# Twelve units' transposes moved from TensorE to DMA, and one early x load moved to another queue

### What does this kernel compute?

```python
def reference(x, c, w_ada, b_ada, norm_gain, w_in, q_gain, k_gain, sink, w_s, b_s, w_out):
    cond = jax.nn.silu(c)                                # x is (2, 8192, 1024) float32
    for l in range(2):
        ada = cond @ w_ada[l] + b_ada[l]
        shift, scale, gate = jnp.split(ada, 3, axis=-1)
        h = _rms(x) * norm_gain[l]
        h = h * (1.0 + scale[:, None, :]) + shift[:, None, :]
        proj = h @ w_in[l]                               # 1024 x 2816
        q, k, v, g_attn, u, v_gm, g_gm = jnp.split(proj, splits, axis=-1)
        attn = _windowed_gqa(q, k, v, q_gain[l], k_gain[l], sink[l])   # +-128 tokens, 8 heads, 2 kv heads
        gm = _chunked_gmlp(u, v_gm, w_s[l], b_s[l])                    # chunks of 128 tokens
        y = jnp.concatenate([attn * jax.nn.silu(g_attn), gm * jax.nn.silu(g_gm)], axis=-1)
        x = x + gate[:, None, :] * (y @ w_out[l])
    return x
```

### What does the change do?

The units 5 to 9 and 13 to 19 (23 blocks) are no longer transposed by TensorE. SyncE issues one transposing DMA per block, from `xr` straight into `hT`, as soon as VectorE has written `xr` and the users of that `hT` buffer are done; VectorE's modulation keeps its place in the order and works in place on `hT`. The other units keep the TensorE path. Apart from this, unit 4's x is loaded by GpSimd's queue, ahead of `Wout`, instead of SyncE's queue; SyncE's load of the second layer's gate bias waits until `Wout` has landed; and in step 1 ScalarE squares unit 4 after pair 1's first six `prob` activations instead of between the gates.

```diff
-    early = (2, 3)
+    by_dma = [n.u for n in units if 5 <= n.u <= 9 or n.u >= 13]
+    early = (2, 3, 4)
...
+    def turned(n):
+        if n.u in by_dma:
+            return d_tr, sum(16 * m.n for m in units[:n.u + 1] if m.u in by_dma)
+        return s_tr, pe_turns(n)
... TensorE, step(g)
-            if turns:
+            if turns and turns[-1].u not in by_dma:
                 turn(turns[-1], 0, bC)
...
-            if turns:
+            if turns and turns[-1].u not in by_dma:
                 turn(turns[-1], 1, bC)
... ScalarE square() and VectorE normed()
-                ac.wait_ge(s_tr, 2 * n.u)
+                for m in units[max(n.u - 2, 0):n.u]:
+                    ac.wait_ge(*turned(m))
... ScalarE, second(1)
             gate_gmlp(a, 0, bD)
-            square(norms[0])
             gate_gmlp(a, 1, bB)
             prob(a, 0, 1, 0)
             v_square(a, 0, bA)
...
             prob(a, 0, 1, 2)
+            square(norms[0])
             scale(norms[0])
... VectorE, modulate()
-            ve.wait_ge(s_tr, 2 * n.u + hf + 1)
+            if n.u in by_dma:
+                ve.wait_ge(*turned(n))
+            else:
+                ve.wait_ge(s_tr, pe_turns(n) - 1 + hf)
...
+                    to = hT[n.u % 3][:, kc, i0 * 128:i1 * 128]
                     x = nc.vector.tensor_scalar(
-                        out=hT[n.u % 3][:, kc, i0 * 128:i1 * 128], in0=tb[:, c * 256 + i0 * 128:c * 256 + i1 * 128],
+                        out=to, in0=to if n.u in by_dma else tb[:, c * 256 + i0 * 128:c * 256 + i1 * 128],
... GpSimd's queue, start
         nc.gpsimd.dma_start(out=spare[:], in_=gate0_d[:, 6:8]...).then_inc(d_gate0[1], 16)
+        load_x(units[4])
         load_wout(0)
... SyncE's queue
+        def turn(n):
+            m = units[n.u - 3]
+            sy.wait_ge(s_vv, m.u + 1)
+            if m.pair:
+                sy.wait_ge(s_vg, 2 * m.pair.g + 2)
+                sy.wait_ge(s_u, 2 * m.pair.g + 2)
+            for i in range(n.n):
+                sy.wait_ge(s_xr, n.before + i + 1)
+                nc.sync.dma_start_transpose(out=hT[n.u % 3][:, :, i * 128:(i + 1) * 128], in_=xr[i][:]
+                                            ).then_inc(d_tr, 16)
...
         for l in range(DEPTH):
+            if l:
+                sy.wait_ge(d_wo[1], 16)
             nc.sync.dma_start(out=gate_bc[:, l, :], in_=bada_gate_d[l].partition_broadcast(128)
                               ).then_inc(d_gbias[l], 16)
-        for i in range(2):
-            load_x(units[4], i)
         for g in range(NPAIR):
             prev, a, b = at_step(g)
+            for n in turn_at(g):
+                if n.u in by_dma:
+                    turn(n)
             store(prev, 1)
             refill(prev)
```

More of the change, by code:

```diff
@@ L194, in build_program @@
     d_st = [[sem(f"d_st{s}_{i}") for i in range(2)] for s in range(4)]
-    d_xe = [[sem(f"d_xe{u}_{i}") for i in range(2)] for u in (2, 3)]
+    d_xe = [[sem(f"d_xe{u}_{i}") for i in range(2)] for u in (2, 3, 4)]
     d_xh = sem("d_xh")
@@ L220, in build_program @@
     s_out, s_om, s_oa = sem("s_out"), sem("s_om"), sem("s_oa")
-    early = (2, 3)
+    by_dma = [n.u for n in units if 5 <= n.u <= 9 or n.u >= 13]
+    d_tr = sem("d_tr")
+    early = (2, 3, 4)
     groups = []
@@ L247, in at_step, with pe_turns @@
         return p[0], p[1], p[2] if g else None
+    def pe_turns(n):
+        return sum(2 for m in units[:n.u + 1] if m.u not in by_dma)
+    def turned(n):
+        if n.u in by_dma:
+            return d_tr, sum(16 * m.n for m in units[:n.u + 1] if m.u in by_dma)
+        return s_tr, pe_turns(n)
     def kslot(n, i):
@@ L982, in normed @@
                 ve.wait_ge(s_ms, gi + 1)
-                ve.wait_ge(s_tr, 2 * n.u)
+                for m in units[max(n.u - 2, 0):n.u]:
+                    ve.wait_ge(*turned(m))
                 nc.vector.tensor_scalar(out=xr[i][:], in0=x_buf(n, i)[0][:], scalar1=msb[gi % 2][:, j:j + 1],
```

### Where does the old version spend its time?

The page is one execution under the profiler, slowest core; times in us unless marked ns, Lnnn a source line. Parts: engine busy times, 40 slices in busy tenths (PEclk is TensorE's granted clock), DMA queues, the critical chain, the costliest instruction groups (busy, mean ns, idle before and its releaser), DMA issues.

```text
span 684.8 us, 14616 instructions; the slowest of 8 cores (678.9 to 684.8 us)
## 1 busy us (share of the span) xinstructions
PE 615.9 (90%) x5045; PEld 431.9 (63%) x5045; DVE 438.6 (64%) x769; ACT 402.0 (59%) x762; POOL 128.6 (19%) x160
## 2 busy tenths in 40 slices
PE   0169883998999999999999999999999999999994
PEld 0157462565676767676767776767676767676751
DVE  0284251775757577777677876767676767676664
ACT  2126663455666657675667775757575757575650
POOL 6024010221213030202021323020202020202010
PEclk9999996999999999999999999999999999999997
DMA  8999995191918235302122967320202020100001
GB/s 140 207 201 169 205 184 120 47 182 50 210 38 189 59 97 120 124 32 93 63 94 55 209 139 135 114 93 32 93 32 93 32 94 32 63 32 32 32 32 61
DMA packets 16931, 68.99 MB, mean 101 GB/s; under 512 B 2004, under 2 KB 2132, under 8 KB 14940
## 3 DMA queue, kind: packets, MB, share of 16 engines
q0 software_dynamic: 6336, 30.94, 26.3%
q1 hardware_dynamic: 10524, 37.13, 15.4%
HBM read 79.07 MB, written 17.83 MB: 141 GB/s over the span
## 4 chain that ended last, share of the span: by engine, by line
PE 76%; DMA 10%; another core or an unknown queue 5%; DVE 3%; ACT 2%; issue 2%; SPq 1%; POOL 0%; ACTq 0%; DVEq 0%; POOLq 0%
PE ps L402 29%; PE ps L482 16%; DMA sb_xres<-xin 10%; PE ps L413 8%; PE ps L449 6%; PE ps L465 6%; PE ps L371 2%; PE ps L388 2%; PE ps L357 2%; PE ps L426 1%; PE ps L434 1%; PE ps L422 1%; PE ps L347 1%; PE ps L325 0%
## 5 line engine op out<-in xcount | busy, mean ns | idle before, releaser
L402 PE MATMUL ps<-sb_hT,sb_WA 128*128 128x256 bf16 x1920 | 221.6, 273 | 2.6 <-ACT sb_sg L735 2.0
L402 PEld LDWEIGHTS ps<-sb_hT,sb_WA 128*128 128x128 bf16 x1920 | 187.1, 98 | 27.5 <-issue 3.2
L792 ACT ACTIVATE sb_PT<-ps 128x512 bf16<-128x512 f32 x204 | 114.5, 586 | 14.6 <-PE ps L449 14.0
L1376 POOL COPY sb_Kz<-sb_Kn 64x1536 bf16<-64x1536 bf16 (+1 forms) x40 | 56.0, 1399 | 225.6 <-DVE sb_Kn L1016 223.0
L449 PE MATMUL ps<-sb_Qz,sb_Kz 128*128 128x256 bf16 x408 | 72.0, 275 | 16.7 <-ACT sb_PT L792 16.6
L1388 POOL TENSOR_TENSOR sb_rden<-sb_rden,sb_sg 128x512 f32<-128x512 f32 x34 | 39.3, 1155 | 241.1 <-ACT sb_rden L801 241.1
L482 PE MATMUL ps<-sb_Wout,sb_yTa 128*128 128x512 bf16 x272 | 72.5, 390 | 4.8 <-DVE sb_yTa L1092 4.6
L482 PE MATMUL ps<-sb_Wout,sb_yTm 128*128 128x512 bf16 x272 | 70.8, 383 | 0.0
L413 PE MATMUL ps<-sb_WA,sb_hT 128*128 128x512 bf16 x272 | 65.6, 385 | 0.0
L1041 DVE TENSOR_REDUCE sb_ssv<-sb_vsq 128x8 f32<-128x512 bf16 x34 | 23.3, 686 | 64.7 <-ACT sb_vsq L761 64.2
L1104 DVE TENSOR_TENSOR ps<-ps,sb_gate_bc 128x512 f32<-128x512 f32 x68 | 47.1, 693 | 27.1 <-PE ps L482 27.0
(11 more groups left out here) (113 smaller groups left out, 745.8 us busy)
## 6 DMA issues: line engine op xcount, KB each, us to landing
x<-sb_xres SPq DMA_DIRECT2D x18, 512.0 KB, 3.0
sb_xres<-x SPq DMA_DIRECT2D x17, 512.0 KB, 4.1
out<-sb_xres SPq DMA_DIRECT2D x16, 512.0 KB, 2.9
sb_xres<-xin SPq DMA_DIRECT2D x14, 512.0 KB, 5.5
sb_WB<-ada POOLq DMA_DIRECT2D x12, 512.0 KB, 9.4
sb_Wout<-w_out POOLq DMA_DIRECT2D x4, 1024.0 KB, 38.1
sb_Wout<-ada POOLq DMA_DIRECT2D x4, 512.0 KB, 25.2
sb_spare<-ada POOLq DMA_DIRECT2D x4, 512.0 KB, 14.8
```

Source lines behind the costliest of these rows:

```text
L402: m = nc.tensor.matmul(pj[:, jj * 256:(jj + 1) * 256], lhsT=W[:, kc, c0:c0 + 128], rhs=H[:, kc, :], start=(kc == 0), stop=(kc == 7))
L792: nc.scalar.activation(out=PT[kv * 3 + r][:], in_=ps[3 + t % 2][:], func=AF.Exp).then_inc(s_pt, 1)
L1376: nc.gpsimd.tensor_copy(out=Kz[kv][half, :, c:c + n.w], in_=bass.AP(tensor=v.tensor, offset=v.offset, ap=[list(v.ap[0]), [0, 6], list(v.ap ...
```

### How long did it take before?

| | |
|---|---|
| time, median of 3 runs | 685.74 us (685.47 to 772.46) |
| the profiled execution: its own time / its span (slowest core) | 685.84 / 684.8 us |
| spans of the 8 cores | 678.9 to 684.8 us |
| busy PE / DVE / ACT / POOL | 615.9 (90%) / 438.6 (64%) / 402.0 (59%) / 128.6 us (19%) |
| core 0, 98 to 114 us: PE busy, granted clock, DMA share | 8.41 us, 0.85, 0.90 |
| core 0, 114 to 150 us: the same | 32.94 us, 0.88, 0.39 |
| core 0, 500 to 600 us: the same | 100.00 us, 1.00, 0.16 |
| both halves of `Wout`, issued by GpSimd after 38 us: median time to landing | 68.5 us |

### What did the forecast say?

TensorE bounds the kernel from about 200 us, one wait for data before. 685.7 - 10.4 (transposes) - 10.7 (wait) - 2 (clock) = 662.6 us; about 1.5 us given back makes 664 us, range 657 to 676.

### Faster or slower?

Run time went down by 3.2%.

| | before | after |
|---|---|---|
| median, us (range, runs) | 685.61 (685.15 to 772.46, 4) | 663.61 (661.61 to 666.45, 4) |
| ratio, with its 95% interval | | 0.9684 (0.964 to 0.9729) |
| span of the profiled execution, slowest core | 684.8 us | 662.6 us |
| spans of the 8 cores | 678.9 to 684.8 us | 660.0 to 662.6 us |
| 80 to 160 us, core 0: PE busy, granted clock | 64.94 us, 0.90 | 73.60 us, 0.96 |

The kernel became 3.2% faster, 22.0 us by the medians. Some executions of the kernels in this document, such as the 772.46 us of the kernel before, were disturbed and ran far above the rest; the medians include them and the ratios leave them out.

The account below looks back on a forecast made before the run.

Parts of the forecast that it names:

- The transposes' time: Steady steps: eight transposes hold TensorE 0.45 us, not their busy row's 0.61; removing them for 23 blocks saves 10.4 us.
- Room for the DMA: Steps: from xr written to VectorE wanting the result, both blocks have 20 us; expected to need under 10.
- The strongest way to a slower kernel: Transposing DMAs over 20 us per two blocks delay stores and refills, some 3 us waits in 12 steps: about 700 us; slower: 0.11.
- The wait for unit 4's x: Start: ScalarE stands at unit 4's squares, TensorE waits 10.7 us behind; x ahead of Wout and later squares remove it.
- The clock: Start, behind the wait: gate0's matmuls ran at a low clock; with no wait, 2 us more gained.
- About 1.5 us given back at the start: Start: an allowance of about 1.5 us lost again, taking the sum from 662.6 to 664 us.
- Wout comes later by at most x's share: Start: loading x first delays Wout by no more than x's share, so little of the gain is lost.
- need `Wout` some 10 us of work after the wait: Start: TensorE first needs Wout at 122.98 us, some 10 us of work after the wait, leaving slack for its delay.
- the other 4.7 us of TensorE's waits for ScalarE: Start: of 15.4 us of waits, those beyond 10.7 us belong to a later refill and stay.
- No new wait: Steps: the transposing DMAs land in time for VectorE and make no engine wait anew.

### Why was the prediction right in its time, and where its steps missed?

The forecast was 664 us, 657 to 676; the kernel took 663.61 us, with a ratio of 0.9684 (0.964 to 0.9729). The main cause: TensorE bounds the kernel, and the change took off it some 12 us of transposes with the waits in front of them, and one wait of 10.7 us for data with the low clock behind it. With the DMA transposes alone the kernel had a ratio of 0.9831, with the early load alone 0.9846, and the product, 0.9680, is that of the whole change.

**The transposes' time, 10.4 us forecast, confirmed.** The step was to take a transpose at the distance to the next matmul (0.45 us for eight) and not at its busy row (0.61 us), for 23 blocks. Steps that lost 16 transposes became 0.85 to 0.9 us shorter. With 184 transposes of a constant tile put back on TensorE, their results unread and the DMAs kept, the kernel became some 10 us slower, and the stretch from step 2 to the end took 495.5 us, against 483.7 us in the changed kernel and 495.8 us before. So the gain is TensorE's own time, not the shorter modulation (1.11 us a half instead of 1.37) nor the end of ScalarE's wait for the transposes. The Trainium skill, "TensorE: Matmul & The Clock Gate", section "Wait — 56ns, not 53.3ns?", gives a start-to-start of 55.6 ns for 128 columns at the full clock, from which I estimate 0.445 us for eight. The 0.45 us of the trace agree.

**Room for the DMA, right.** The forecast gave the DMA 20 us and reckoned with under 10. A transposing DMA took 3.2 us from issue to landing, 4.0 to 4.3 us where loads of weights or x ran beside it, and the result lay ready some 15 us before VectorE took it. The strongest way to a slower kernel, DMAs of over 20 us that hold up stores and refills, did not happen. The page "DMA: Bandwidth & Descriptors" of the Trainium skill, section "Latency and other measured facts", gives transposing DMAs an effective 261 GB/s where the middle dimension is not contiguous. The traces have only the whole way of one block of 256 KB, 3.2 us, which with its fixed part included is 82 GB/s, so they neither confirm nor refute it.

**The wait for unit 4's x, 10.7 us forecast, 10.8 us measured**, and the mechanism as put: ScalarE stood at the squares until 113.4 us and held the activations that TensorE needed. But the forecast gave the credit to queue and later squares together. With the queue changed and the squares at their old place the ratio was 0.9672, no slower than with both, and no core waits there. With the squares late and the old queue it was 0.9748: the wait shrank to 2.2 to 7.2 us on the eight cores and moved behind VectorE. So the later squares by themselves are worth over half of the start's gain, and nothing once x is early; there they even bring TensorE the new wait of 0.6 us. What does it is that x is issued at 39.8 us instead of 78.3 us; it lands 58.7 us later, at about 99 us, before ScalarE comes to it. In the kernel before, SyncE had stood until 77.3 us at a wait for a weight ahead of this load. Whether an issue by SyncE ahead of that wait would do as well, and what the gate bias's later load adds, was not tried.

**The clock, 2 us forecast, 2.8 us measured.** After the wait the same matmuls took 5.71 us to the first product with `Wout`; they now take 2.93 us. Of these the 512-column matmuls of `gate0` went at 3.41 / 8 = 0.426 us each, the 1.2 GHz level, and now go at 0.22 us, the 2.4 GHz level. The granted clock from 105 to 126 us was 0.67 and is 1.00.

**"About 1.5 us given back at the start" was too small: it was 2.6 us.** The wait and the clock gave 10.8 + 2.8 = 13.6 us, and 10.95 us of them were left in step 2. The first part was lost ahead of the wait's place, where the changed kernel's clock fell: TensorE waited 2.08 us for VectorE instead of 1.72 us, and the granted clock from 80 to 92 us was 0.86 instead of 1.00 (so on seven of the eight cores; 0.98 to 1.00 in the kernel before). From these matmuls to those of `gate0` it was 12.77 us before and is 14.11 us. Before, then after:

```profile
87.41 0.81 PE L465 MATMUL ps<-sb_PT,sb_Vaug 128*128 128x512 bf16 x3 [1.72 <-DVE sb_yTa L1092]
...
100.18 1.46 PE L325 MATMUL ps<-sb_WB,sb_xh 128*128 128x512 bf16 x6
```

```profile
86.95 1.39 PE L479 MATMUL ps<-sb_PT,sb_Vaug 128*128 128x512 bf16 x3 [2.08 <-DVE sb_yTa L1112]
...
101.06 1.46 PE L339 MATMUL ps<-sb_WB,sb_xh 128*128 128x512 bf16 x6
```

The changed kernel, 0.5 us ahead at the first of these rows, was 0.9 us behind at the second. Another 0.7 us went with the new wait of 0.6 us for VectorE's values, and 1.1 us as unit 5's x came that much later: 0.88 + 0.68 + 1.08 = 2.64 us. Why VectorE's result comes later in step 0 stays open. It does so in every run that loads unit 4's x early, and in none that doesn't.

**"Wout comes later by at most x's share" was not what happened: it came no later.** Its two halves were issued 0.95 us later and landed 66.9 us after issue instead of 68.5 us (medians). The second gate bias, which used to run beside it from 77.8 us on, now waits behind it; that this is the reason was not tried. The forecast also had TensorE need `Wout` some 10 us of work after the wait. The wait ends at 117.06 us and the first product starts at 122.77 us, so it was 5.7 us, and it did not matter. The step that put the other 4.7 us of TensorE's waits for ScalarE down to a later refill, to stay as they are, failed too: 4.1 us of them stand in step 0, 3.3 us of these at 74.5 us, and are there unchanged; the refill's own was 0.65 us, and it grew to 1.74 us.

**"No new wait" and the missed terms of the steps.** The steps gave 11.67 us instead of 10.4. In steps 2 to 4 the transposes had stood behind VectorE's additions for adacol and the gate bias, since they shared a bank. These waits left with the transposes, and the three steps gained 2.1 us more than their transposes' time. The table of waits shows only 1.4 us of it, but the distances show all: from the scores ahead of the transposes to those behind them it was 1.18, 1.18 and 1.73 us in these steps, against 0.66 us in a late one. The first of them:

```profile
178.45 0.38 PE L449 MATMUL ps<-sb_Qz,sb_Kz 128*128 128x256 bf16 x2
179.12 0.68 PE L357 MATMUL ps<-sb_mats,sb_xr 128*128 128x128 bf16 x8 [0.29 <-DVE sb_adacol L1115]
179.63 0.38 PE L449 MATMUL ps<-sb_Qz,sb_Kz 128*128 128x256 bf16 x2
```

Step 9 gave 0.65 us less than the others: there the refill of x and the second layer's `Wout` come late, and ScalarE waits 2.2 us and TensorE 0.5 us for them. With the transposing DMAs but the start as before, step 9 gained 0.8 to 0.9 us on five of the six cores whose steps are alike; in the changed kernel it gained 0.0 to 0.8 us. So the loss comes mostly where the step also runs earlier. With the start changed alone the same refill cost one core 4.5 us on ScalarE, without any transposing DMA.

The sum came out within 0.4 us of the measured time by luck, since errors cancelled: the steps gave 1.3 us more than forecast, the clock 0.8 us more, and the start gave back 1.1 us more. Another 0.6 us lies between the medians, which differ by 22.0 us, and the traces, whose last common matmul starts 22.6 us earlier.

### What carries over to other kernels?

Price work on the bounding engine by the distance from its first instruction to the next one behind it, not by its busy row, and then multiply: 23 x 0.45 us was right where 23 x 0.61 would have been 3.7 us too much. A short wait is priced the same way: three waits that the table put at 1.4 us cost 2.1 us by the distance between matmuls. Where an in-order engine waits for a transfer, look first at what queue it stands in and since when: issuing it 38 us earlier removed the wait, while moving its consumer down left 2.2 to 7.2 us of it, behind another engine. A wait on the bounding engine costs more than its length when its clock falls with it, here 2.8 us on top of 10.8.

### What was not expected of the hardware?

- A transposing DMA of one block (128 x 1024 bf16, 256 KB) moves in small packets: there are 24,288 more packets under 512 B than before for 23 DMAs, 1056 for each, and the traffic grows by 6.02 MB, which is 23 x 256 KB. The 16 DMA engines' share of the time for SyncE's queue rose from 15.4% to 23.0% of the span. In the late steps with little other traffic this cost nothing: steps 10 to 13 gained the full 0.9 us of their transposes.
- SyncE's queue needs 2.6 us to issue two such DMAs, as the row at 490.56 us shows, against 0.33 us for one plain store.
- VectorE's modulation of four 128 x 256 bf16 tiles took 1.11 us from and to SBUF and 1.37 us from PSUM.
